# A delta rule's inverse by doubling: its transposed form turned from a copy, not accumulated beside it

**Profiler page.** How to read it: one execution, slowest core, us unless ns; L and a number is a source line. 1 busy time by engine, 2 the same in 40 slices (tenths; PEclk the granted TensorE clock), 3 DMA queues, 4 the chain that set the end, 5 groups by cost and what they waited for, 6 DMA issues and landing times.

```text
span 1024.8 us, 19751 instructions
## 1 busy us (share of the span) xinstructions
PE 996.1 (97%) x8302; PEld 976.0 (95%) x8302; DVE 623.9 (61%) x651; ACT 474.7 (46%) x521; POOL 70.6 (7%) x63
## 2 busy tenths in 40 slices
PE   6999999999999999999999999999998999999997
PEld 6999999988999999999999999999997999999996
DVE  5755555788764376555548655555788376555553
ACT  5543444645553265443446543443656264443442
POOL 0110010100000001010110101010100001100100
PEclk9999999999999999999999999999999999999999
DMA  7666565454422246656665665656443045566651
GB/s 245 219 210 195 197 204 183 146 152 136 124 86 80 83 164 207 205 173 198 199 196 170 212 196 174 205 174 231 158 165 110 15 139 190 190 193 192 203 184 42
DMA packets 136035, 172.80 MB, mean 169 GB/s; under 512 B 4293, under 2 KB 123322, under 8 KB 135994
## 3 DMA queue, kind: packets, MB, share of 16 engines
q1 hardware_dynamic: 134176, 171.26, 51.7%
q10 hardware_dynamic: 1818, 0.96, 0.3%
HBM read 171.15 MB, written 1.05 MB: 168 GB/s over the span
## 4 chain that ended last, share of the span: by engine, by line
PE 87%; DVE 7%; ACT 3%; DMA 1%; issue 1%; POOL 0%; DVEq 0%; POOLq 0%; SPq 0%; ACTq 0%
PE bank L349 24%; PE bank L350 24%; PE bank L354 24%; PE bank L638 6%; DVE w_lo L327 2%; PE bank L1429 2%; ACT w_hi L315 1%; DMA raw<-in_ffn_w_up 1%; PE bank L873 1%; PE bank L857 1%; PE bank L868 1%; DMA work<-in_x 1%; DVE work L1272 1%; ACT h_hi_rest L419 0%; PE bank L1489 0%
## 5 line engine op out<-in xcount | busy, mean ns | idle before, releaser
L327 DVE TENSOR_TENSOR w_lo<-raw,w_hi 128x2048 fp32r<-128x2048 f32 x154 | 354.4, 2301 | 190.0 <-ACT w_hi L315 190.0
L349 PE MATMUL bank<-h_hi_rest,w_hi 128*128 128x256 f32 x1428 | 394.8, 278 | 0.4 <-DVE h_lo_rest L431 0.4
L350 PE MATMUL bank<-h_lo_rest,w_hi 128*128 128x256 f32 x1428 | 393.7, 277 | 0.0
L354 PE MATMUL bank<-h_hi_rest,w_lo 128*128 128x256 f32 x1428 | 385.2, 277 | 0.0
L315 ACT ACTIVATE w_hi<-raw 128x2048 fp32r<-128x2048 f32 x159 | 302.7, 1909 | 155.7 <-PE bank L354 139.7
L349 PEld LDWEIGHTS bank<-h_hi_rest,w_hi 128*128 128x128 f32 x1428 | 269.2, 188 | 0.8 <-DVE h_lo_rest L431 0.6
L350 PEld LDWEIGHTS bank<-h_lo_rest,w_hi 128*128 128x128 f32 x1428 | 269.1, 188 | 0.0
L354 PEld LDWEIGHTS bank<-h_hi_rest,w_lo 128*128 128x128 f32 x1428 | 264.1, 188 | 0.0
L349 PE MATMUL bank<-act_hi,w_hi 128*128 128x256 f32 x480 | 132.7, 276 | 1.1 <-DVE act_lo L582 1.1
L354 PE MATMUL bank<-act_hi,w_lo 128*128 128x256 f32 x480 | 132.6, 276 | 0.0
L350 PE MATMUL bank<-act_lo,w_hi 128*128 128x256 f32 x480 | 132.6, 276 | 0.0
(11 more groups left out here) (276 smaller groups left out, 1258.1 us busy)
## 6 DMA issues: line engine op xcount, KB each, us to landing
raw<-in_ffn_w_up SPq DMA_DIRECT2D x44, 1024.0 KB, 5.3
raw<-in_ffn_w_down SPq DMA_DIRECT2D x44, 1024.0 KB, 4.8
raw<-in_ffn_w_gate SPq DMA_DIRECT2D x43, 1024.0 KB, 5.4
raw<-in_hyb_w_in SPq DMA_DIRECT2D x14, 1024.0 KB, 5.3
raw<-in_swa_w_qkv SPq DMA_DIRECT2D x6, 1024.0 KB, 5.0
raw<-in_hyb_w_out SPq DMA_DIRECT2D x4, 1024.0 KB, 5.6
raw<-in_swa_w_o SPq DMA_DIRECT2D x4, 1024.0 KB, 5.2
work<-in_x SPq DMA_DIRECT2D x2, 512.0 KB, 5.8
```

Source lines behind the costliest of these rows:

```text
L327: nc.vector.tensor_tensor(w_lo[slot(ch)][:], raw[:, slot(ch), :], w_hi[slot(ch)][:].bitcast(F32), ALU.subtract).then_inc(lo_split, 1)
L349: nc.tensor.matmul(out_ap, w_hi[s][:, wcols], mv_hi, start=start, stop=False, skip_group_check=True)
L350: i = nc.tensor.matmul(out_ap, w_hi[s][:, wcols], mv_lo, start=False, stop=False, skip_group_check=True)
L354: return nc.tensor.matmul(out_ap, w_lo[s][:, wcols], mv_hi, start=False, stop=stop, skip_group_check=True)
```

**Timings so far.**

| what | value |
|---|---|
| time, median of 3 runs | 1023.87 us (1023.36 to 1026.7) |
| the profiled execution's time, and its span | 1026.56 us, 1024.8 us |
| TensorE busy | 996.1 us, 97% |
| VectorE busy | 623.9 us, 61% |
| ScalarE busy | 474.7 us, 46% |
| chain that ended last: TensorE | 87% |
| chain: L873, L857, L868 | 1% each |

**Task.**

```python
m = jnp.einsum("bhncd,bhnsd->bhncs", k_beta, k) * decay
rhs = jnp.concatenate([v_beta, k_beta * jnp.exp(g_cum)[..., None]], axis=-1)
sol = lax.linalg.triangular_solve(m, rhs, left_side=True, lower=True, unit_diagonal=True)
...
def hybrid_gdn_shortconv(h, w_in, gdn_conv_w, a_log, dt_bias, out_norm, sc_conv_w, w_out):
    p = h @ w_in
    ...
    o = gated_delta_chunked(q, k, v, beta, g)
    ...
    return jnp.concatenate([o, y_sc], axis=-1) @ w_out
```

**Change tried.** The transposed accumulation is left out, at the start and at each level. `turn_inverse` transposes the copy `inv` into `ACC[b]` behind the left products of levels 2 to 5 and behind `last_left`; ScalarE copies it to `inv_t` there, behind its copies of the left products. Level 1 reads the `inv_t` that VectorE wrote for the start.

```diff
@@ start (TensorE)
+            def turn_inverse():
+
                 for b in range(TB):
                     for h in range(HEADS):
-                        mm(head(ACC[b], h), ident, one(inv_t, b, h), start=(h == 0), stop=False,
-                           skip_group_check=True)
+                        i = nc.tensor.transpose(head(ACC[b], h), one(inv, b, h), ident)
+                    i.then_inc(inverse_t_added, 1)
+
@@ left
                     i.then_inc(left_done, 1)
+                if n > 1:
+                    turn_inverse()
@@ right
                     i.then_inc(inverse_added, 1)
-                for b in range(TB):
-                    for h in range(HEADS):
-                        i = mm(head(ACC[b], h), one(prod, b, h), one(inv_t, b, h), start=False, stop=False,
-                               skip_group_check=True)
-                    i.then_inc(inverse_t_added, 1)
@@ start and right (ScalarE)
-                for b in range(TB if n else 0):
+
+            def copy_turned(n):
+                for b in range(TB):
                     act_e.wait_ge(inverse_t_added, TB * (n - 1) + b + 1)
                     a(by_pair(inv_t, b), bank_pair(ACC[b]), ACT.Copy).then_inc(inverse_t_copied, 1)
+
@@ left
                     a(by_pair(prod, b), bank_pair((AUX, AUX2)[b]), ACT.Copy).then_inc(left_copied, 1)
+                if n > 1:
+                    copy_turned(n - 1)
@@ last_left
                         .then_inc(left_copied, 1)
+                copy_turned(N_LEVEL - 1)
```

**Predicted.** TensorE was taken to bound the inverse and what follows: 10.74 us of products removed, about 5.1 us of transposes added, a net gain of 5.6 us. Forecast 1018.2 us, range 1016.0 to 1020.6 us.

**After the run.** New time over old: 0.9938, so faster.

The kernel after takes 1019.91 us (median of 6 runs, 1018.56 to 1020.43) where the kernel before, run beside it, takes 1025.53 us: ratio 0.9938, 95% interval 0.9925 to 0.995, so 5.6 us by the medians and 6.4 us by the ratio. The forecast was 1018.2 us, in 1016.0 to 1020.6 us.

The account below looks back on a forecast made before the run.

Parts of the forecast that it names:

- TensorE sets the pace through the inverse: Between 246 and 313 us TensorE is the bound, busy 49.00 of 49.00 us from 258 to 307 us.
- VectorE's masks would still come in time: Near 255 us VectorE works through a backlog, but its masks still come before the left products that read them.
- what follows would pass the saving on: After the inverse TensorE is the bound too, so nearly the whole saving should reach the kernel's end.
- What the transposes cost: Eight transposes at each of five places, priced from the turns of v at 1.02 us: about 5.1 us added.
- cheaper case: If the 1.02 us holds an entry cost the new transpose groups do not pay, the net gain is 6.2 us.
- ScalarE's copies stay hidden: Between turn and right product, a 2.8 us half chunk of projection covers the hand-over and 1.2 us of copies.
- way to a slower kernel: Right products wait for uncovered turn, copies and hand-over: 12.5 us against 10.74 removed, ending near 1025.6 us.
- ScalarE's order as a source of gain: Follow-up's rival: ScalarE's new order frees 1.2 us behind each right product; alone it would give 1020 to 1023 us.

**Why the prediction was right.**

**What bounds the stretch.** The prediction said that TensorE sets the pace through the inverse and that what is taken from its stream comes off the end. That held, and it is the main cause of the outcome: the change takes 96 matmul instructions out of a stream that never waits there, 6 x 1.79 = 10.74 us, and puts 40 transposes in. With the removed products put back as work that nothing reads, the kernel took 1031.03 us against 1019.91, 11.1 us more, and a level of the inverse grew by 1.79 us. From the start's products to the attention's the trace went from 72.05 to 65.70 us, 6.35 us; the whole kernel gained 6.4 us by the ratio of 0.9938. The prediction also said that VectorE's masks would still come in time, and that what follows would pass the saving on: TensorE waits for nothing in that stretch after the change either, once the start has begun, and the gain of the whole is that of the stretch.

**How near the number is.** The forecast was a gain of 5.6 us, and the medians differ by 5.6 us. That fit is in part luck: the trace of the stretch gives 6.35 us and the ratio 6.4. The forecast time, 1018.2 us, starts from 1023.87 us, the median of three executions; beside the kernel after, the kernel before took 1025.53 us. That moved start is as large as the whole miss of 1.7 us.

**What the transposes cost.** The prediction took 1.02 us for eight, from the turns of v in the kernel before: 5.1 us for five groups, and named a cheaper case in which 1.02 held an entry cost. The cheaper case is what happened, so this term was too high, by 0.6 us, and by 0.15 us more for the turns of v. A group behind 128x128 products took 0.87 us on the chain, and only the one behind the 64x64 products of the last level took 1.02; the turns of v, now behind other transposes, fell to 0.87. So 4 x 0.87 + 1.02 - 0.15 = 4.35 us, and 10.74 - 4.35 = 6.39 us, beside 6.35 in the trace. Issuing each transpose twice made a group 1.75 us and the kernel 1024.92 us.

**Why a transpose is half of a product.** In the trace a product of 128x128 in float32 is two weight loads and two matmuls, a transpose one of each, and either pair passes in 0.11 us (1.79 / 16 and 0.87 / 8). The Trainium skill's page "TensorE: Matmul & The Clock Gate", section "LDWEIGHTS (loading the stationary operand)", gives a load the columns over 1.2 in ns; for 128 columns that makes 107 ns, an estimate, and the trace's pace agrees with it. The trace of the kernel after speaks for the load as what sets the pace, not for the columns that pass: sixteen instructions that load 128 columns and pass a single one (L910) take 1.68 us, 0.105 us each, and sixteen that load 64 columns and pass 64 (L881) take 1.07 us, 0.067 us each. No run changed the load alone. The Trainium skill's page "TensorE: Matmul & The Clock Gate" says in its section "Part 4: PE-mode transpose" that the full clock does not engage for a transpose. With each turn doubled, amid other matmuls, the granted clock was 1.00 (the 2.4 GHz level) from 258 to 304 us, so no such loss shows here.

**Whether ScalarE's copies stay hidden.** The prediction said that the half chunk of projection between a turn and its reader covers them. They end 2.0 us before the right product starts. With the turn moved behind the half chunk the trace shows five waits of TensorE for a copy, and a level takes 10.61 us where it took 9.96.

**What an uncovered turn would have cost.** The prediction's way to a slower kernel priced it at 1.0 us of turn, both copies and 0.3 us of hand-over at each level, 12.5 us, and so 1025.6 us. That was too dear: the right product of the first block needs only the first copy, and the second copy runs beside that product. The run with the turn just ahead of its reader measured a ratio of 0.9976 to the kernel before: still faster, by 2.5 us. So even with nothing to cover the turn the change would have paid.

**ScalarE's order as a source of gain.** The copies moved alone, with all products kept, gave 1026.86 us, ratio 1.0005 (0.9994 to 1.0016), and a level of 10.88 us as before. No gain from there shows.

**What to carry to other kernels.**

Where TensorE's stream has no waits, count its instructions, shape by shape: a float32 product of 128x128 shows as two of 0.11 us and a transpose as one, so where a copy of the matrix is made anyway, its transposed form is cheaper turned from that copy than computed beside it. Take a group's price from the chain, and look at what stands ahead of it (0.87 or 1.02 us here). Put independent work between the turn and its reader, and price a missing cover from the first block's copy if the blocks are released one by one; here that gave 0.3 us a level, and a level grew by 0.65.

**What the runs showed of the hardware.**

The granted clock fell for about three microseconds in a place where TensorE's own work does not explain it. In three of the six profiled executions (with only ScalarE's copies moved, with the turn just ahead of the right product, with each transpose issued twice) it dropped behind the sixteen one-column matmul instructions of the phase `k_turn` (eight products; L909 to L911), and in the others it stayed at 1.00 there. The kernel before and the one with ScalarE's copies moved give TensorE the same instructions, and only the second fell. Windows of the kernel with the turn just ahead of the right product (us, busy us of PE, PEld, DVE, ACT, POOL, then PEclk, DMA share, GB/s):

```profile
309.00:311.00 2.00, 2.00 (x26) 1.93 (x26) 0.37 (x1) 2.00 (x3) 0.00 (x0) 1.00 0.00 0
311.00:312.00 1.00, 1.00 (x11) 1.00 (x10) 1.00 (x3) 0.53 (x3) 0.00 (x0) 0.96 0.07 16
312.00:313.00 1.00, 1.00 (x6) 1.00 (x6) 1.00 (x1) 0.00 (x0) 0.00 (x0) 0.50 0.00 0
313.00:314.00 1.00, 1.00 (x7) 1.00 (x7) 1.00 (x1) 0.00 (x0) 0.00 (x0) 0.50 0.00 0
314.00:315.00 1.00, 1.00 (x6) 1.00 (x6) 0.12 (x1) 0.00 (x0) 0.00 (x0) 0.50 0.00 0
315.00:316.00 1.00, 1.00 (x10) 1.00 (x9) 0.00 (x0) 0.00 (x0) 0.00 (x0) 0.83 0.60 164
316.00:317.00 1.00, 1.00 (x11) 1.00 (x10) 0.00 (x0) 0.00 (x0) 0.00 (x0) 1.00 0.99 347
```

At 0.50, the 1.2 GHz level, 6 or 7 matmuls pass in a microsecond where 11 do at 1.00; TensorE was busy before the fall, with those sixteen instructions. From 311 to 316 us the granted clock adds up to 3.29 of 5.00 us, a loss of 1.7 us. It is not the only such place: all six profiled executions fall once more between 784 and 802 us, for 1.7 us of lost clock in the kernel after and 3.4 in the kernel before, where TensorE had been idle from 789 to 791 us. The times of one kernel go with its mean granted clock: the ten executions of the kernel with the turn just ahead of the right product run from 1020.23 us at a mean of 1.0 to 1026.61 at 0.992. At one mean clock the change's gain is steady: at 0.997 the kernel before averages 1025.68 us (10 executions) and the kernel after 1018.95 (3), at 0.995 1026.90 (9) and 1020.34 (3), 6.7 and 6.6 us apart, though the two were not timed in the same round. Why the clock falls behind `k_turn` in one execution and not in the next stays open; no run tried it.
